# Reordering the prologue of an encoder-layer kernel: column vectors first, row tiles in their own buffers

## Chip, cores, metric

The kernel runs on one core of one Trainium2 chip. The metric is the device time of one execution in microseconds, lower is better. Times of one engine are those of the hardware profile.

## The reference

One layer of a hybrid encoder over x of 2048 x 1024 float32 (weights float32):

```
x    = layer_norm(x, ln_in_g, ln_in_b)
proj = x @ w_in + b_in              # a 512 | gate 512 | q 512 | k 128 | v 128
conv = silu(layer_norm(depthwise_conv31(a * sigmoid(gate))))
attn = sliding-window attention of 8 q heads over 2 kv heads, window 128, with sinks
x    = layer_norm(ALPHA * x + concat(conv, attn) @ w_out + b_out)
x    = layer_norm(ALPHA * x + HierMoE(x))   # 32 experts, 2 per token
```

## The kernel before

All engines are programmed by hand, each with its own instruction order and with semaphores between them. The front part walks over four chunks of 512 rows (`c`), each made of four row tiles of 128 (`j`). The rest is routing, 32 experts and the final layer norm; the change touches it only in the semaphores of the final loads.

The prologue (chunk 0) is what matters here:

- SyncE loads row tiles `j` 0 and 1 of x into the two halves of `xt`. Then it issues 20 small loads, all counted on one semaphore `ld_small`: five broadcasts of a 1024-vector to 128 partitions (512 KB each), smaller broadcasts, the router weights `wr`, and last the column vectors: gains and biases as rows `vrow`, the conv weights `wrow`, and the attention sinks in two loads. Then come four raw weight tiles (`load_raw`, 512 KB each, of 14), x tile 2, and so on.
- TensorE waits for `ld_small` (L1085), transposes the vectors into bank `OB`; ScalarE copies them to `cols`. All per-channel gains and biases of ScalarE are columns of it.
- Per row tile: VectorE takes the statistics and scales (`ln1`, L1622) with a reciprocal root from GpSimd (`rstd`, L580). TensorE makes eight transposes into the two banks `TP` (`x_transposes`, L707). ScalarE applies gain and bias in place and writes a rounded copy `xTh` (`xT_evac`, L1216, L1219). VectorE writes the remainder `xTl` (`xT_rest`, L1629). A tile waits for the one before it since all use `TP`.
- GpSimd makes the scaled residual of the row tile in `xb`, two instructions on 128 x 1024 (`residual`, L587, L589), and SyncE stores it (`store_res`, L377); the next residual waits for this store. `ag_b` and `ab_b`, its operands, are first folded by VectorE (L1946, L1947).
- Weight tiles: ScalarE casts a raw tile to its high part in one of four ring slots (`tile_high`, L1228), VectorE writes the rest (`tile_rest`, L1636), SyncE stores both for later chunks (`store_tile`) and loads the next raw tile. TensorE projects 14 tiles of 24 matmuls (L725; the v tile L750). A ring slot is free again when TensorE has used the tile four before.
- VectorE interleaves the 124 conv taps of the chunk (L1681, L1684) with the weight rests in a written order, then does `ln1` of the first two row tiles of chunk 1, whose loads SyncE issues after those of `w_out`, then more taps, then the evacuation of v (L1700), and after it the first attention period. TensorE's channel mean (L817) waits for the last tap.

Of the kernel before, what the change touches and what calls it, by code (L numbers as in the profile page):

```python
# [25 lines left out]
ALU = mybir.AluOpType  # L26
# [39 lines left out]
def build(nc, x, ln_in_g, ln_in_b, w_in, b_in, w_dw, ln_conv_g, ln_conv_b, sinks, w_out, b_out,  # L66
          ln_mix_g, ln_mix_b, w_rg, b_rg, w_re, b_re, w1, w3, w2, ln_ffn_g, ln_ffn_b, out):
    ctx = ExitStack()
    with ctx:
# [80 lines left out]
        mix = (acc, mixc)  # L150
        ag_b = stage("ag_b", [P, D])
# [84 lines left out]
        def carve(t, sizes):  # L236
# [36 lines left out]
        HT = OB  # L273

        S = {n: sem(n) for n in (
            "passed", "c_ident", "c_tri", "c_ones", "c_fold", "c_halo", "c_vhalo", "cols_tr", "cols_in",
# [15 lines left out]
        x_in = [sem(f"x_in{i}") for i in range(2)]  # L292
        r_in = [sem(f"r_in{i}") for i in range(NRT)]
# [4 lines left out]
        f_in = [sem(f"f_in{i}") for i in range(NT)]  # L298
# [48 lines left out]
        ]  # L347
        at_row = 0
        for vec in (ln_in_g, ln_in_b, b_in0[0:2 * CONV], b_in0[K0:V0], ln_conv_g[0], ln_conv_b[0]):
            n = vec.shape[0] // P  # L350
            SMALL.append((vrow[at_row:at_row + n, :], vec.rearrange("(k p) -> k p", p=P)))
            at_row += n

        SMALL.append((vrow[at_row:at_row + GQ, :].rearrange("g (a d) -> g a d", a=NKV),
                      b_in0[Q0:K0].rearrange("(a g d) -> g a d", a=NKV, g=GQ)))
        SMALL.append((wrow, w_dw0))
        for g in range(2):
            SMALL.append((sink_b[g * AC:(g + 1) * AC, :],
                          sinks[0].rearrange("(a c g) -> a g c", a=1, g=2)[:, g, :].broadcast_to([AC, GQ])))
        NSMALL = len(SMALL)  # L360
# [5 lines left out]
        def _(sp):  # L366
# [6 lines left out]

            def store_res(c, j):
# [4 lines left out]
            def load_res(c, j):  # L379
                n = 4 * c + j  # L380
                sp.wait_ge(S["xb_out"], 16 * (n + 1))
# [13 lines left out]
            for t, src in SMALL:  # L395
                sp.dma_start(t, src, allow_slow_non_contiguous=True).then_inc(S["ld_small"], 16)
# [31 lines left out]
            for n in range(NRAW):  # L428
                load_raw(n)
            load_x(0, 2)  # L430
            store_res(0, 0)
            store_tile(0)
            load_raw(NRAW)
            store_res(0, 1)
            load_x(0, 3)
            for n in range(1, NW):
                store_tile(n)
                if n + NRAW < NW:
                    load_raw(n + NRAW)
                if n == 3:  # L440
                    store_res(0, 2)
                    store_res(0, 3)
# [10 lines left out]
            def period(c):  # L453
                if c == 0:
                    load_x(1, 0)
                    load_x(1, 1)
                else:
# [88 lines left out]
            for t in range(NT):  # L546
                sp.dma_start(fin[:, t, :], sum_t[t]).then_inc(f_in[t], 16)
# [7 lines left out]
        def _(pool):  # L555
# [18 lines left out]
            pool.wait_ge(S["ld_small"], 16 * NSMALL)  # L574
            pool.wait_ge(S["c_fold"], 2)

# [5 lines left out]
            def residual(c, j):  # L582
# [4 lines left out]
                pool.tensor_tensor(xb[:, :], xt[:, j % 2, :], ag_b[:, :], ALU.mult).then_inc(S["xb_st"], 1)  # L587
# [14 lines left out]
            for j in range(TT):  # L602
                ln1_rstd(0, j)
                residual(0, j)
# [97 lines left out]
        def _(pe):  # L702
            def x_transposes(c, j):
                pe.wait_ge(S["ln1_done"], 4 * c + j + 1)
                for h in range(2):
                    for k in range(4):
                        m = pe.transpose(TP[h][:, k * P:(k + 1) * P],  # L707
                                         xt[:, j % 2, (4 * h + k) * P:(4 * h + k + 1) * P], ident[:, :])
# [376 lines left out]
            pe.wait_ge(S["ld_small"], 16 * NSMALL)  # L1085
# [5 lines left out]
            for j in range(TT):  # L1091
                if j:
                    pe.wait_ge(S["xT_ready"], 2 * j)
# [13 lines left out]
            first_period()  # L1107
            pe.wait_ge(S["ld_wout"], 16 * (CT + NKV))
# [97 lines left out]
        def _(act):  # L1206
            def xT_evac(c, j):
# [3 lines left out]
                for h in range(2):  # L1211
                    act.wait_ge(S["xtr_done"], 2 * (4 * c + j) + h + 1)
                    for k in range(4):
                        kk = 4 * h + k
                        t = TP[h][:, k * P:(k + 1) * P]
# [4 lines left out]
                             TP[h][:, :].rearrange("p (k n) -> p k n", k=4)).then_inc(S["xh_ready"], 1)  # L1220
# [254 lines left out]
            act.wait_ge(S["ld_small"], 16 * NSMALL)  # L1475
# [111 lines left out]
            def total(t):  # L1587
                act.wait_ge(f_in[t], 16)
# [17 lines left out]
        def _(dve):  # L1606
# [8 lines left out]
            def ln1(c, j):  # L1615
                n = 4 * c + j
                t = xt[:, j % 2, :]
# [603 lines left out]
```

## Time and profile before

| | us |
|---|---|
| median of 3 runs | 1963.07 (1962.17 to 1963.26) |
| the profiled execution, its own time | 1963.83 |
| its span | 1962.1 |
| TensorE busy | 1659.6 (85%) |
| VectorE busy | 1329.7 (68%) |
| ScalarE busy | 798.5 (41%) |
| GpSimd busy | 351.0 (18%) |

The span is what the profile's rows cover; the execution's own time is 1.7 us more. PE is TensorE, DVE VectorE, ACT ScalarE, POOL GpSimd, SPq SyncE's queue of DMA issues. Starts are counted from the span's start. An arrow in brackets names what ended an engine's wait.

### The profile page before, as it was taken

How to read it: one execution, taken by the hardware profiler on the slowest of the kernel's cores; microseconds unless marked ns; L12 is line 12 of the kernel's file. 1: busy time of each engine (PE TensorE's matmuls, PEld its weight loads, DVE VectorE, ACT ScalarE, POOL GpSimd, SP SyncE). 2: the span in 40 equal slices, each digit the busy share in tenths (PEclk: the TensorE clock that was granted, in tenths of full speed). 3: DMA queues.
4: the chain of work that ended last, by engine and by line, in shares of the span. 5: the costliest groups of instructions: out<-in, count | busy, mean ns of one | idle time of the engine just before them, and what ended most of it. 6: DMA issues, size and time to landing. Idle time of an engine off the chain costs nothing.

```text
span 1962.1 us, 23063 instructions
## 1 busy us (share of the span) xinstructions
PE 1659.6 (85%) x7569; PEld 1282.4 (65%) x7570; DVE 1329.7 (68%) x1780; ACT 798.5 (41%) x1374; POOL 351.0 (18%) x333
## 2 busy tenths in 40 slices
PE   1791599999999899689559999999999999999940
PEld 0681478457855675464347888888888887888830
DVE  3468969895969685723469845774574698574947
ACT  2312332423242231131037734663463577364735
POOL 2202202200211000000023221221222121222125
PEclk9995699998999799769779999999999999999975
DMA  6873224324431334021419976887685999678965
GB/s 194 262 246 129 82 94 157 120 86 149 151 129 65 126 143 150 33 76 54 171 53 334 343 219 187 291 308 232 183 290 174 353 369 380 207 259 288 360 202 231
DMA packets 145867, 386.46 MB, mean 197 GB/s; under 512 B 17486, under 2 KB 27887, under 8 KB 138638
## 3 DMA queue, kind: packets, MB, share of 16 engines
q1 hardware_dynamic: 131662, 334.31, 46.8%
q0 software_dynamic: 14144, 51.39, 10.9%
q8 instruction: 33, 0.54, 0.1%
q14 instruction: 28, 0.23, 0.0%
HBM read 312.27 MB, written 73.40 MB: 197 GB/s over the span
## 4 chain that ended last, share of the span: by engine, by line
PE 65%; DVE 16%; DMA 7%; issue 5%; POOL 3%; ACT 3%; SPq 1%; POOLq 0%; DVEq 0%; ACTq 0%
PE bank L725 12%; PE bank L1153 8%; DVE big L1684 8%; PE bank L1155 8%; PE bank L1154 8%; PE bank L796 6%; DMA arena<-in_w_dram 5%; PE bank L1170 4%; PE bank L1168 4%; PE bank L1169 4%; PE bank L1134 2%; PE bank L750 2%; PE bank L811 1%; PE bank L817 1%; POOL rs L580 1%
## 5 line engine op out<-in xcount | busy, mean ns | idle before, releaser
L1684 DVE SCALAR_TENSOR_TENSOR big<-big,cols 128x512 f32<-128x512 f32 x480 | 358.9, 803 | 3.2
L2119 DVE TENSOR_TENSOR rest<-arena,high 128x1024 fp32r<-128x1024 f32 x256 | 300.1, 1219 | 54.6 <-ACT high L1526 54.2
L1153 PE MATMUL bank<-high,xeh 128*128 128x512 f32 x768 | 305.4, 398 | 13.8 <-DVE xel L2111 13.8
L1155 PE MATMUL bank<-high,xel 128*128 128x512 f32 x768 | 300.6, 391 | 0.0
L1154 PE MATMUL bank<-rest,xeh 128*128 128x512 f32 x768 | 300.3, 391 | 0.0
L1526 ACT CAST high<-arena 128x1024 fp32r<-128x1024 f32 x256 | 253.5, 1053 | 81.0 <-DVE big L2098 38.4
L725 PE MATMUL bank<-xTh,ring 128*128 128x512 f32 x832 | 271.9, 402 | 5.1 <-DVE xTl L1629 5.1
L796 PE MATMUL bank<-arena,big 128*128 128x512 f32 x512 | 233.1, 610 | 1.6 <-ACT big L1301 1.6
L725 PEld LDWEIGHTS bank<-xTh,ring 128*128 128x128 f32 x832 | 160.8, 193 | 45.3 <-DVE xTl L1629 5.8
L1153 PEld LDWEIGHTS bank<-high,xeh 128*128 128x128 f32 x768 | 145.0, 189 | 44.8 <-issue 16.0
L796 PEld LDWEIGHTS bank<-arena,big 128*128 128x128 f32 x512 | 97.6, 195 | 117.1 <-issue 115.3
L725 PE MATMUL bank<-xTl,ring 128*128 128x512 f32 x416 | 165.5, 398 | 0.0
L1155 PEld LDWEIGHTS bank<-high,xel 128*128 128x128 f32 x768 | 145.0, 189 | 31.2
L1154 PEld LDWEIGHTS bank<-rest,xeh 128*128 128x128 f32 x768 | 145.3, 189 | 29.1
L580 POOL TENSOR_TENSOR rs<-ve,mhalf 128x1 f32<-128x1 f32 x32 | 33.1, 1033 | 695.0 <-DVE ve L1644 422.0
L1168 PE MATMUL bank<-high_w,heh 128*128 128x512 f32 x384 | 154.3, 402 | 3.3 <-DVE rest L2163 3.3
L2163 DVE TENSOR_TENSOR rest<-arena,high_w 128x1024 fp32r<-128x1024 f32 x128 | 148.1, 1219 | 6.1 <-ACT high_w L1569 6.1
L1170 PE MATMUL bank<-high_w,hel 128*128 128x512 f32 x384 | 150.8, 393 | 0.0
L1169 PE MATMUL bank<-rest,heh 128*128 128x512 f32 x384 | 150.4, 392 | 0.0
L1569 ACT CAST high_w<-arena 128x1024 fp32r<-128x1024 f32 x128 | 124.8, 1055 | 2.7 <-DMA arena<-in_w_dram 2.7
L2137 DVE TENSOR_TENSOR big<-big,bank 128x512 f32<-128x512 f32 x48 | 32.8, 684 | 123.5 <-PE bank L1155 123.5
L656 POOL DMA_INDIRECT big<-x_d,idx x50 | 51.2, 1024 | 320.8 <-PE bank L1134 314.5
(206 smaller groups left out, 2347.8 us busy)
## 6 DMA issues: line engine op xcount, KB each, us to landing
arena<-in_w_dram SPq DMA_DIRECT2D x96, 2048.0 KB, 14.9
ring<-wi_d SPq DMA_DIRECT2D x42, 1024.0 KB, 4.8
wi_d<-ring SPq DMA_DIRECT2D x14, 1024.0 KB, 5.2
big<-in_x_dram SPq DMA_DIRECT2D x16, 512.0 KB, 4.9
res_d<-big SPq DMA_DIRECT2D x16, 512.0 KB, 3.0
arena<-res_d SPq DMA_DIRECT2D x16, 512.0 KB, 5.6
x_d<-arena SPq DMA_DIRECT2D x16, 512.0 KB, 2.7
sum_d<-arena SPq DMA_DIRECT2D x16, 512.0 KB, 3.6
```

Of the source, the lines that this page charges most:

```text
L725: m = pe.matmul(dst, w[:, a, :], b_[:, k, :], start=(k == 0 and j == 0), stop=(k == KD - 1 and j == 2))
L796: m = pe.matmul(PR[i % 4][:, :], mt[:, k % CT, j * P:(j + 1) * P], wout[:, k, n * 512:(n + 1) * 512], start=(k == 0), stop=(k == KD - 1))
L1153: pe.matmul(dst[:, :], xeh[:, k, :], wh13[s][w][:, k, :], start=(k == 0), stop=False)
L1154: pe.matmul(dst[:, :], xeh[:, k, :], wl[s][w][:, k, :], start=False, stop=False)
L1155: m = pe.matmul(dst[:, :], xel[:, k, :], wh13[s][w][:, k, :], start=False, stop=(k == KD - 1))
L1168: pe.matmul(YB[n][:, :], heh[:, f, :], wh2[:, f, c0], start=(f == 0), stop=False)
L1169: pe.matmul(YB[n][:, :], heh[:, f, :], wl[s][2][:, f, c0], start=False, stop=False)
L1170: m = pe.matmul(YB[n][:, :], hel[:, f, :], wh2[:, f, c0], start=False, stop=(f == KE - 1))
L1526: act.copy(wh13[s][w][:, 2 * q:2 * q + 2, :], we[s][w][:, 2 * q:2 * q + 2, :])\
L1684: m = dve.scalar_tensor_tensor(mix[c % 2][:, ct, :], u[:, ct, k:k + T], w, mix[c % 2][:, ct, :], ALU.mult, ALU.add)
L2119: dve.tensor_tensor(wl[s][w][:, k2, :], we[s][w][:, k2, :], f32(wh13[s][w][:, k2, :]), ALU.subtract)\
L2163: dve.tensor_tensor(wl[s][2][:, q, :], we[s][2][:, q, :], f32(wh2[:, q, :]), ALU.subtract)\
```

## The change

- The small loads are split. The ten broadcasts and router weights stay in `SMALL`; the loads of rows and sinks are `ROWS`, with a semaphore of their own, and are issued right after x tiles 0 and 1. Then come raw weight tile 0, x tile 2, raw 1, x tile 3, raw 2 and 3, and only then `SMALL`.
- x tiles 2 and 3 of chunk 0 go into two slots of `rt` (free then), and the four row tiles use four different pairs of PSUM banks.
- GpSimd does the four reciprocal roots first and the four residuals after VectorE's folding, which now stands after weight rest 5.
- Residual stores stand behind weight tiles 4 to 7 in SyncE's order, and the two x loads of chunk 1 behind weight tile 8, ahead of the `w_out` loads.
- The final loads use eight semaphores instead of sixteen; loads 8 to 15 wait for loads 0 to 7.

```
+        def x_tile(c, j):
+            return rt[:, j - 2, :] if c == 0 and j >= 2 else xt[:, j % 2, :]
+        XB0 = (TP, bank[2:4], bank[4:6], bank[6:8])
+        def x_banks(c, j):
+            return XB0[j] if c == 0 else TP
...
@@ SyncE
-            for t, src in SMALL:
-                sp.dma_start(t, src, allow_slow_non_contiguous=True).then_inc(S["ld_small"], 16)
+            for t, src in ROWS:
+                sp.dma_start(t, src, allow_slow_non_contiguous=True).then_inc(S["ld_rows"], 16)
...
-            for n in range(NRAW):
-                load_raw(n)
-            load_x(0, 2)
-            store_res(0, 0)
-            store_tile(0)
-            load_raw(NRAW)
-            store_res(0, 1)
-            load_x(0, 3)
-            for n in range(1, NW):
-                store_tile(n)
+            load_raw(0)
+            load_x0(2)
+            load_raw(1)
+            load_x0(3)
+            load_raw(2)
+            load_raw(3)
+            for t, src in SMALL:
+                sp.dma_start(t, src, allow_slow_non_contiguous=True).then_inc(S["ld_small"], 16)
+            for n in range(NW):
                 if n + NRAW < NW:
                     load_raw(n + NRAW)
-                if n == 3:
-                    store_res(0, 2)
-                    store_res(0, 3)
+                store_tile(n)
+                if 4 <= n < 4 + TT:
+                    store_res(0, n - 4)
+                if n == 8:
+                    load_x(1, 0)
+                    load_x(1, 1)
...
             for t in range(NT):
-                sp.dma_start(fin[:, t, :], sum_t[t]).then_inc(f_in[t], 16)
+                if t >= NT // 2:
+                    sp.wait_ge(f_in[t - NT // 2], 16)
+                sp.dma_start(fin[:, t, :], sum_t[t]).then_inc(f_in[t % (NT // 2)], 16)
@@ GpSimd
-            pool.wait_ge(S["ld_small"], 16 * NSMALL)
-            pool.wait_ge(S["c_fold"], 2)
...
             for j in range(TT):
                 ln1_rstd(0, j)
+            pool.wait_ge(S["c_fold"], 2)
+            for j in range(TT):
                 residual(0, j)
@@ TensorE
-            pe.wait_ge(S["ld_small"], 16 * NSMALL)
+            pe.wait_ge(S["ld_rows"], 16 * NROWS)
...
             for j in range(TT):
-                if j:
-                    pe.wait_ge(S["xT_ready"], 2 * j)
+                if j == TT - 1:
+                    pe.wait_ge(S["cols_in"], 1)
                 x_transposes(0, j)
...
             first_period()
+            pe.wait_ge(S["ld_small"], 16 * NSMALL)
             pe.wait_ge(S["ld_wout"], 16 * (CT + NKV))
@@ VectorE
+            dve.wait_ge(S["c_halo"], 2)
+            ln1(0, 0)
+            ln1(0, 1)
+            xT_rest(0, 0)
+            tile_rest(0)
+            ln1(0, 2)
+            xT_rest(0, 1)
+            tile_rest(1)
+            ln1(0, 3)
+            xT_rest(0, 2)
+            tile_rest(2)
+            xT_rest(0, 3)
+            tile_rest(3)
+            dve.wait_ge(S["cols_in"], 1)
+            tile_rest(4)
+            tile_rest(5)
             dve.wait_ge(S["ld_small"], 16 * NSMALL)
+            dve.wait_ge(S["ld_rows"], 16 * NROWS)
 
             dve.tensor_scalar(ag_b[:, :], ag_b[:, :], ALPHA, None, ALU.mult).then_inc(S["c_fold"], 1)
             dve.scalar_tensor_tensor(ab_b[:, :], ab_b[:, :], ALPHA, xb[:, :], ALU.mult, ALU.add)\
                .then_inc(S["c_fold"], 1)
-            dve.wait_ge(S["c_halo"], 2)
-            ln1(0, 0)
-            ln1(0, 1)
-            for j in range(TT):
-                if j >= 2:
-                    ln1(0, j)
-                tile_rest(j)
-                xT_rest(0, j)
-            dve.wait_ge(S["cols_in"], 1)
-            tile_rest(4)
-            tile_rest(5)
             glu(0, 0)
```

## Rows read from the trace of the kernel before

**Rows 1.** The page's 40 slices (busy tenths), TensorE.
```profile
PE   1791599999999899689559999999999999999940
```

**Rows 2.** The chain that ended last, 0 to 180 us (start, length, what).
```profile
17.19 7.82 DMA sink_b<-in_sinks_dram
...
63.38 56.79 PE bank L725 x240
...
130.24 16.87 DMA big<-in_x_dram
...
158.81 17.42 DVE big L1684 x20
```

**Rows 3.** Timeline of TensorE, 186 to 248 us (start, length, engine, line).
```profile
186.04 1.97 PE L707 MATMUL bank<-ident,big 128*128 128x128 f32 x8 [33.58 <-DVE xTl L1629]
...
247.38 6.05 PE L817 MATMUL bank<-big,cmean 128*128 128x512 f32 x8 [5.66 <-DVE big L1684]
```

**Rows 4.** Timeline, DMA issues of SyncE, 0 to 18 us.
```profile
0.84 0.86 SPq L372 DMA_DIRECT2D big<-in_x_dram  x2
...
14.18 0.28 SPq L396 DMA_DIRECT2D big<-in_ln_in_b_dram  x1
```

**Rows 5.** Stretches: busy us of five engines, TensorE's granted clock, DMA share, GB/s.
```profile
4.00:5.00 1.00, 0.00 (x0) 0.00 (x0) 0.00 (x0) 0.00 (x0) 0.00 (x0) 1.00 0.93 373
...
22.00:23.00 1.00, 0.00 (x0) 0.00 (x0) 0.00 (x0) 0.00 (x0) 0.00 (x0) 1.00 0.05 0
23.00:24.00 1.00, 0.00 (x0) 0.00 (x0) 0.00 (x0) 0.00 (x0) 0.00 (x0) 1.00 0.70 198
...
82.19:121.85 39.66, 39.66 (x177) 32.84 (x176) 33.03 (x43) 10.66 (x12) 0.00 (x0) 1.00 0.86 264
```

**Rows 6.** Timeline, one round of the row-tile loop and its ends.
```profile
27.73 1.05 ACT L1228 CAST ring<-big 128x1024 fp32r<-128x1024 f32 x1
...
44.65 1.28 DVE L1610 BATCH_NORM_STATS2 bst<-big 128x6 f32<-128x512 f32 x2
...
47.13 0.81 DVE L1622 TENSOR_SCALAR big<-big,mv,rs 128x1024 f32<-128x1024 f32 x1 [0.66 <-POOL rs L580]
...
48.09 1.94 PE L707 MATMUL bank<-ident,big 128*128 128x128 f32 x8 [7.35 <-DVE big L1622]
...
49.22 1.48 ACT L1216 ACTIVATE bank<-bank,cols 128x128 f32<-128x128 f32 x4 [4.26 <-PE bank L707]
...
53.20 1.05 ACT L1228 CAST ring<-big 128x1024 fp32r<-128x1024 f32 x1
...
62.63 0.69 DVE L1629 TENSOR_TENSOR xTl<-bank,xTh 128x512 fp32r<-128x512 f32 x1 [1.31 <-ACT xTh L1219]
```

**Rows 7.** Timeline of VectorE: the folding's second instruction, the first GLU, bn_stats of chunk 1.
```profile
25.64 1.22 DVE L1947 SCALAR_TENSOR_TENSOR big<-big 128x1024 f32<-128x1024 f32 x1
...
82.19 0.75 DVE L1656 SCALAR_TENSOR_TENSOR big<-bank,cols,big 128x512 f32<-128x512 f32 x1 [2.64 <-PE bank L725]
...
147.12 1.29 DVE L1610 BATCH_NORM_STATS2 bst<-big 128x6 f32<-128x512 f32 x2 [12.12 <-DMA big<-in_x_dram]
```

**Rows 8.** Timeline, VectorE and GpSimd: a residual beside taps, and taps alone.
```profile
152.78 2.34 POOL L587 TENSOR_TENSOR big<-big 128x1024 f32<-128x1024 f32 x1
...
152.85 2.82 DVE L1622 TENSOR_SCALAR big<-big,mv,rs 128x1024 f32<-128x1024 f32 x1 [0.66 <-POOL rs L580]
...
155.20 2.67 POOL L589 TENSOR_TENSOR big<-big 128x1024 f32<-128x1024 f32 x1
...
155.59 2.82 DVE L1684 SCALAR_TENSOR_TENSOR big<-big,cols 128x512 f32<-128x512 f32 x1
...
227.89 5.38 DVE L1684 SCALAR_TENSOR_TENSOR big<-big,cols 128x512 f32<-128x512 f32 x8
```

**Rows 9.** Residual stores of L377, 0 to 200 us: from issue to landing.
```profile
DMA to landing us min/median/max: 2.8/2.9/7.1
```

**Rows 10.** Timeline of ScalarE in the final layer norm, its second tile.
```profile
1902.93 1.06 ACT L1589 ACTIVATE big<-arena 128x1024 f32<-128x1024 f32 x1 [0.41 <-DMA arena<-sum_d]
```

More of the change, by code:

```diff
@@ L292, in build @@
         x_in = [sem(f"x_in{i}") for i in range(2)]
+        x0_in = [sem(f"x0_in{i}") for i in range(2)]
         r_in = [sem(f"r_in{i}") for i in range(NRT)]
@@ L297, in build @@
         w2_in = [sem(f"w2_in{i}") for i in range(2)]
-        f_in = [sem(f"f_in{i}") for i in range(NT)]
+        f_in = [sem(f"f_in{i}") for i in range(NT // 2)]
         def at(t, i):
@@ L347, in build @@
         ]
+        ROWS = []
         at_row = 0
@@ L350, in build @@
             n = vec.shape[0] // P
-            SMALL.append((vrow[at_row:at_row + n, :], vec.rearrange("(k p) -> k p", p=P)))
+            ROWS.append((vrow[at_row:at_row + n, :], vec.rearrange("(k p) -> k p", p=P)))
             at_row += n
-        SMALL.append((vrow[at_row:at_row + GQ, :].rearrange("g (a d) -> g a d", a=NKV),
-                      b_in0[Q0:K0].rearrange("(a g d) -> g a d", a=NKV, g=GQ)))
-        SMALL.append((wrow, w_dw0))
+        ROWS.append((vrow[at_row:at_row + GQ, :].rearrange("g (a d) -> g a d", a=NKV),
+                     b_in0[Q0:K0].rearrange("(a g d) -> g a d", a=NKV, g=GQ)))
+        ROWS.append((wrow, w_dw0))
         for g in range(2):
-            SMALL.append((sink_b[g * AC:(g + 1) * AC, :],
+            ROWS.append((sink_b[g * AC:(g + 1) * AC, :],
                           sinks[0].rearrange("(a c g) -> a g c", a=1, g=2)[:, g, :].broadcast_to([AC, GQ])))
-        NSMALL = len(SMALL)
+        NSMALL, NROWS = len(SMALL), len(ROWS)
         block = ctx.enter_context(nc.Block())
@@ L372, in load_x, with load_x0 @@
                 sp.dma_start(xt[:, j % 2, :], x_d[n]).then_inc(x_in[j % 2], 16)
+            def load_x0(j):
+                sp.dma_start(x_tile(0, j), x_d[j]).then_inc(x0_in[j - 2], 16)
             def store_res(c, j):
@@ L380, in load_res @@
                 n = 4 * c + j
-                sp.wait_ge(S["xb_out"], 16 * (n + 1))
+                sp.wait_ge(S["xb_out"], 16 * max(n + 1, TT))
                 if n >= NRT:
@@ L453, in period @@
             def period(c):
[L454 to L457, printed above, removed]
+                if c:
                     for j in range(NRT):
@@ L1587, in total @@
             def total(t):
-                act.wait_ge(f_in[t], 16)
+                act.wait_ge(f_in[t % (NT // 2)], 16 * (t // (NT // 2) + 1))
                 act.activation(junk[:, t % 2, :], fin[:, t, :], ACT.Identity, accum_out=sums[:, t:t + 1]).then_inc(S["f_sum"], 1)
@@ L1616, in ln1 @@
                 n = 4 * c + j
-                t = xt[:, j % 2, :]
-                dve.wait_ge(x_in[j % 2], 16 * (2 * c + j // 2 + 1))
+                t = x_tile(c, j)
+                if c == 0 and j >= 2:
+                    dve.wait_ge(x0_in[j - 2], 16)
+                else:
+                    dve.wait_ge(x_in[j % 2], 16 * (2 * c + j // 2 if c else 1))
                 statistics(t, "ln1_st", 3, n, 0)
```

16 lines of the change are left out of this document (8 added, 8 removed).

## The prediction

> **What bounds the kernel now.** I read the page's 40 slices first, then the chain that ended last, the timeline of the first 250 us by engine, and the table of stretches. In the slices TensorE is at nine tenths in nearly all of the span; the poor ones near the start are slices 1, 4 and 5, that is 0 to 49 and 147 to 245 us [rows 1]. The change touches only the first 150 us (and one array of semaphores at the very end), so it can be worth something only if the stretch up to about 250 us is a chain whose start it moves. It is. The chain goes over the landing of the last small load at 25.0 us, through four row tiles, to the first projection matmul at 63.38 us; later it lies in the load of the next chunk's x and in the conv taps on VectorE [rows 2]. TensorE then waits for the last tap before the channel mean at 247.38 us [rows 3], and from there on the rest follows in fixed order. What is saved ahead of 247.4 us should be saved at the end.
>
> **Part 1, the column vectors come first.** TensorE's transposes of the vectors wait for one semaphore of all 20 small loads. The last of them, the second half of the sinks, is issued at 17.19 us and lands 7.82 us later, at 25.0 [rows 2]. Ahead of it in the queue lie five 512 KB broadcasts and the router weights. In the new order SyncE issues two x tiles (to 1.70 us), then ten row loads. Eight of these were issued between 14.18 and 17.19, in 3.0 us [rows 4]; with some 0.3 for the ninth, the tenth goes out at 5.1. With the same 7.8 us it lands at 12.9; I take 13.0. Bounds: at best it lands as fast as the nearest undisturbed transfer, a residual store with 2.9 us [rows 9], at 8.0. At worst the row loads do nothing until the x bulk is through, at about 5.0 (DMA still moves 373 GB/s from 4 to 5 us), and then need all of 14.18 to 25.01 us, so 15.8 [rows 4, 5]. I take the value that keeps the same last transfer with the same neighbours. Gain 12.0, bounds 9.3 to 17.
>
> The first raw weight tile goes behind the rows, as before. Its data began to move at about 23.1 us, two before the sinks landed [rows 5], and ScalarE's first cast at 27.73 needed no wait for it. The same offset holds in the new order, so data move from 11.1. Raw 0, x tile 2, raw 1, x tile 3, raw 2 and 3 are 3.1 MB; even at the 198 GB/s of the stretch from 23 us [rows 5] each is there before it is asked for (raw 0 and x tile 2 by 17, asked for at 15.7 and 22.5; raw 0 alone by 14; the last by 27, asked for at 31).
>
> **Part 2, four row tiles without handshakes.** From landing to first projection the old kernel takes 63.38 - 25.01 = 38.4 us. Tiles share two x buffers and one pair of PSUM banks, so each is a closed loop of 9.3 us: first half of the transposes 1.1, ScalarE 4.0, VectorE's rest 0.7, then statistics and scaling of the next tile 3.4; TensorE waits 7.35 and ScalarE 4.26 in each [rows 6]. With own buffers and banks ScalarE alone should set the pace: 1.0 for a weight cast and 4.0 for its row tile. Counted from the landing R: 2.7 to the first cast (25.01 to 27.73 [rows 2, 6]: vector transposes, table load, copy), 4 x 5.0 = 20.0, late statistics, and 0.8 from the last ScalarE half to the first matmul (62.63 to 63.38 [rows 2, 6]). Late statistics: VectorE's order is rest of row tile 0, weight rest 0, statistics of row tile 2. ScalarE leaves tile 0 at R + 7.7; VectorE adds 0.7, 1.1 and 3.4, TensorE 1.2: tile 2 is ready at R + 14.1, and ScalarE could take it at R + 13.7. In the same way tile 3 comes 0.7 late. Together 1.1. The sum is 24.6, bounds 23.5 (nothing late) and 27 (each late by double). TensorE starts projecting at 13.0 + 24.6 = 37.6 us: 25.8 us gained in parts 1 and 2.
>
> **Part 3, x of the next chunk.** VectorE sits idle for 12.12 us before bn_stats of chunk 1, whose load is issued at 130.24 behind the w_out loads and lands 16.9 later [rows 2, 7]. The change issues it after weight tile 8's store. By part 4 that is about 53 us after the first projection matmul, while VectorE asks for it at about 81; a landing as slow as 16.9 would still be covered by 11 us. Gain 12.1. The w_out loads now come after it, and TensorE needs them only in the next period, a cover of over 100 us.
>
> **Part 4, what it costs.** The four residuals now run on GpSimd only after VectorE has folded the gains, 18 us after the first projection matmul (from here on s+18). Its second folding instruction took 1.22 us and its first, with one input less, is no longer: at most 2.44, inside the 2.64 us that VectorE waits before its first GLU [rows 7]. But from there on VectorE runs conv taps and weight rests from SBUF. Where a residual ran beside such work, the scaling took 2.82 instead of 0.81 and one tap 2.82 instead of 0.67 [rows 6, 8]: 4.1 us for its two instructions. The 20 taps after it took 17.42, where 0.67 each makes 13.4: again 4.0 for the next residual [rows 2, 8]. Four residuals cost 16.3. Against that, VectorE has 39.66 - 33.03 = 6.6 us of idle between s+18.8 and s+58.5, where it waits for weight tiles [rows 5], and a late VectorE no longer waits there. Going through its order tile by tile I get it 3 us late after the first residual, 4 at weight rest 8, 8 at 10, and 9.5 after 13. So 9.5 us are lost; bounds 0 and 16.3.
>
> A rule of the Trainium skill, page "SBUF — State Buffer", section "SBUF: two separate sides", puts it in general: VectorE with two SBUF inputs and a GpSimd instruction that reads SBUF exclude each other for the whole instruction. By it a GpSimd instruction could hold VectorE for its full length; with 2.34 and 2.67 us [rows 8] that would be 20.0 for the four residuals where the rows give 16.3, and a sum 3.7 us worse.
>
> SyncE's queue also stops at the first residual store until s+23, and raw loads 9 to 12 stand behind residual stores 0 to 3. A round is 5.2 us on GpSimd and 2.9 us (up to 7.1) for the store [rows 8, 9], 9.5 with a tap or a queued load before it. So raw 12 is issued at about s+53 instead of s+33 and lands at about s+60; VectorE, late by then, asks for it at s+63, and TensorE wants it at s+67.7 (7.85 us for the first tile, 5.44 for each other; ten took 56.79 [rows 2]). Covered, but only just: with rounds of 12 us it costs 5 more. The first q tile waits for the third GLU, some 4 us on TensorE, covered by the 33.58 us that it waits later [rows 3].
>
> The final loads share eight semaphores now, so at most eight are outstanding. ScalarE waits 0.41 us for the second tile and for none after it [rows 10]: nothing lost. The two new waits for the remaining small loads (VectorE before the folding, TensorE before w_out) should be met long before: all of 7 MB are in by about 35 us, the first of the two is reached at 54.
>
> **Sum.** -25.8 - 12.1 + 9.5 = -28.4. Against the profiled execution's own 1963.83 this gives 1935.4; that execution is 0.8 above the median of the runs, so 1935.
>
> **Rivals.**
> 1. The residuals are absorbed: their instructions fall into VectorE's waits for weight tiles. Lateness 2 to 4, time about 1929. For it: 6.6 us of such waits. Against: VectorE is busy 83% of that stretch already, and what is late has no wait left.
> 2. Data are late: the row vectors land at 18 or later, or ScalarE waits for raw tiles, or the rounds take 12 us. One of these gives 5 to 8 us, about 1942. For it: between 22 and 23 us DMA stood at 0.05 with only the sinks under way [rows 5], so what holds them is not understood. Against: they keep their place relative to the other rows.
> 3. Not faster: the rounds in SyncE's queue starve the ring. VectorE reaches the rest of weight tile 12 at s+33+3T for a round T; its lateness is then 3T - 20 and eats the 37.9 us gained once T passes 19.3. At T = 21 it is 43 us, time 1969. Traced are 5.2 + 2.9 to 7.1, far from it.
> 4. The gain vanishes because TensorE is the bound in the attention period that follows. Time 1963. TensorE waits there for VectorE for 33.58 us at one place [rows 3], so it has room for all of it.
>
> **Numbers.** Forecast 0.57, rival 1 0.19, rival 2 0.19, rival 3 0.03, rival 4 0.02. The forecast's own range is 1930 to 1940. To leave out no more than 2 in 10 it takes in rivals 1 and 2, with the bounds of the landing (-5.0, +2.8) and of the residuals (-9.5, +6.8), not all at once: 1924 to 1945. A difference of 0.2%, 3.9 us, is about what a measurement of this kernel can tell from no change. Faster 0.95, same 0.02, slower 0.03.
>
> **What would show it.** Vector transposes at 13 us; first projection matmul at 37 to 39; ScalarE with no wait over 1 us between its first cast and there; no DMA wait ahead of bn_stats of chunk 1; taps of 2.7 us beside GpSimd between s+18 and s+55; the channel mean 28 to 29 us earlier than 247.38 [rows 3]. I am wrong if the rows land after 16, if a weight tile makes VectorE wait over 3 us, or if the shift at the channel mean is not the shift at the end.

## The result, and the profile after

| | before | after |
|---|---|---|
| median of 4 runs, us | 1963.16 (1962.17 to 1965.66) | 1935.02 (1933.05 to 1936.27) |
| profiled execution, own time, us | 1963.83 | 1934.88 |
| its span, us | 1962.1 | 1933.2 |

The changed kernel takes 28.1 us less, 1.5%: the ratio of the times is 0.9852, its 95% interval 0.9836 to 0.9867.

The slices of TensorE after, which answer to [rows 1], with the line of the span and the busy times of the same page:

```profile
span 1933.2 us, 23060 instructions
PE 1660.4 (86%) x7569; PEld 1282.8 (66%) x7570; DVE 1344.3 (70%) x1780; ACT 798.8 (41%) x1374; POOL 358.8 (19%) x333
PE   3873899989998998789279999999999999999940
```

TensorE is busy as long as before; slices 1, 4 and 5 are better filled. VectorE is busy 14.6 us longer (1344.3 against 1329.7): the same instructions, some of them held up.

Rows of TensorE and ScalarE up to the first projection matmul, and SyncE's issue of the sinks, answer to [rows 2], [rows 4] and [rows 6] (start, duration, engine, line, operation; idle before and releaser in brackets):

```profile
4.39 1.39 SPq L410 DMA_DIRECT2D sink_b<-in_sinks_dram  x2
13.54 0.29 PE L1100 MATMUL bank<-ident,big 37*128 37x37 f32 x1 [13.54 <-DMA sink_b<-in_sinks_dram]
16.10 1.05 ACT L1243 CAST ring<-big 128x1024 fp32r<-128x1024 f32 x1
27.42 1.48 ACT L1231 ACTIVATE bank<-bank,cols 128x128 f32<-128x128 f32 x4 [0.40 <-PE bank L721]
33.02 1.48 ACT L1231 ACTIVATE bank<-bank,cols 128x128 f32<-128x128 f32 x4 [0.57 <-PE bank L721]
37.89 0.79 PE L739 MATMUL bank<-xTh,ring 128*128 128x512 f32 x1 [4.05 <-DVE xTl L1646]
```

The rows land at 13.54 instead of 25.01. From there ScalarE has only two waits, 0.40 and 0.57, where each row tile cost it 4.26 before [rows 6]; they are the late statistics of tiles 2 and 3. The first projection matmul starts at 37.89 instead of 63.38.

From here the next chunk's x and the taps (timeline of VectorE after, answering to [rows 7] and [rows 8]):

```profile
58.37 1.62 DVE L1654 TENSOR_TENSOR ring<-big,ring 128x1024 fp32r<-128x1024 f32 x1 [0.29 <-ACT ring L1243]
59.92 2.62 DVE L1699 TENSOR_SCALAR big<-big,cols 128x512 f32<-128x512 f32 x1
66.61 7.28 DVE L1702 SCALAR_TENSOR_TENSOR big<-big,cols 128x512 f32<-128x512 f32 x4
74.94 7.93 DVE L1702 SCALAR_TENSOR_TENSOR big<-big,cols 128x512 f32<-128x512 f32 x5
...
119.24 1.28 DVE L1624 BATCH_NORM_STATS2 bst<-big 128x6 f32<-128x512 f32 x2
...
130.92 17.49 DVE L1702 SCALAR_TENSOR_TENSOR big<-big,cols 128x512 f32<-128x512 f32 x20
```

The statistics of chunk 1 have no bracket: the wait of 12.12 is gone. The taps at 66.61 take 7.28 for four where an undisturbed one takes 0.67 to 0.78: two of them were held for 2 us each (2.82 and 2.78 in the chain). GpSimd stands beside them (its timeline; L599 and L601 are the two instructions of a residual):

```profile
56.51 2.41 POOL L599 TENSOR_TENSOR big<-big 128x1024 f32<-128x1024 f32 x1 [25.60 <-DVE big L1982]
58.99 3.26 POOL L601 TENSOR_TENSOR big<-big 128x1024 f32<-128x1024 f32 x1
65.79 3.16 POOL L599 TENSOR_TENSOR big<-big 128x1024 f32<-128x1024 f32 x1 [3.55 <-DMA res_d<-big]
...
133.55 2.95 POOL L599 TENSOR_TENSOR big<-big 128x1024 f32<-128x1024 f32 x1 [3.50 <-DMA res_d<-big]
```

TensorE up to the channel mean (timeline after, answering to [rows 3]):

```profile
91.94 0.79 PE L739 MATMUL bank<-xTh,ring 128*128 128x512 f32 x1 [7.53 <-DVE big L1674]
158.23 1.97 PE L721 MATMUL bank<-ident,big 128*128 128x128 f32 x8 [24.99 <-DVE xTl L1646]
219.56 5.72 PE L831 MATMUL bank<-big,cmean 128*128 128x512 f32 x7 [5.59 <-DVE big L1702]
```

(The view ends at 225 us and shows seven of the eight matmuls of the channel mean.) TensorE now waits 7.53 us ahead of the first q tile, and its long wait before chunk 1's transposes shrank from 33.58 to 24.99. The channel mean starts at 219.56, 27.8 us earlier. The difference at the end of the span is 28.9: chunks 1 to 3 up to the routing gave 3.2 more, and the rest took 2.1 back.

Of the 3.2 us 3.1 lie in two groups of 24 projection matmuls of chunk 2 (chains of before, then of after; the same source line is L725 there and L739 here):

```profile
472.40 7.96 PE bank L725 x24
504.64 7.07 PE bank L725 x24
```

```profile
444.57 6.45 PE bank L739 x24
475.31 5.49 PE bank L739 x24
```

The clock granted to TensorE in them is 0.69 and 0.76 before and 0.86 and 1.00 after (1.00 is its upper level, 2.4 GHz; 0.50 the lower, 1.2 GHz). In a repeat of the changed kernel the two groups take 7.90 and 7.07 us, as in the kernel before, so these 3.1 us aren't the change's. Of the 2.1 us taken back, 1.0 lie in the experts and 1.1 in the final part; the repeat has 0.1 and -0.2 there. Over all the traces below the stretch from the channel mean to the routing varied from 718.6 to 722.8 us.

### The profile page after: what moved, and what is told of

Same layout as the page of the kernel before. It is cut to its first block, busy times and chain, and to the rows that moved or that the text cites. A ratio compares the mean times of both kernels' runs of the same rounds, so it can differ in the third digit from the quotient of the medians.

```text
span 1933.2 us, 23060 instructions
## 1 busy us (share of the span) xinstructions
PE 1660.4 (86%) x7569; PEld 1282.8 (66%) x7570; DVE 1344.3 (70%) x1780; ACT 798.8 (41%) x1374; POOL 358.8 (19%) x333
## 3 DMA queue, kind: packets, MB, share of 16 engines
q1 hardware_dynamic: 131662, 334.31, 47.3%
q0 software_dynamic: 14144, 51.39, 11.1%
## 4 chain that ended last, share of the span: by engine, by line
PE 64%; DVE 18%; DMA 7%; issue 5%; POOL 3%; ACT 3%; SPq 0%; POOLq 0%; DVEq 0%; ACTq 0%
PE bank L739 11%; DVE big L1702 10%; PE bank L1168 8%; PE bank L1170 8%; PE bank L1169 8%; PE bank L810 6%; DMA arena<-in_w_dram 6%; PE bank L1185 4%; PE bank L1184 4%; PE bank L1183 4%; PE bank L1149 2%; PE bank L764 2%; PE bank L825 1%; PE bank L831 1%; POOL rs L592 1%
## 5 line engine op out<-in xcount | busy, mean ns | idle before, releaser
L1702 DVE SCALAR_TENSOR_TENSOR big<-big,cols 128x512 f32<-128x512 f32 x480 | 371.3, 831 | 3.2
L739 PE MATMUL bank<-xTh,ring 128*128 128x512 f32 x832 | 271.4, 402 | 12.6 <-DVE big L1674 7.5
L739 PEld LDWEIGHTS bank<-xTh,ring 128*128 128x128 f32 x832 | 160.2, 193 | 52.9 <-DVE big L1674 8.0
L739 PE MATMUL bank<-xTl,ring 128*128 128x512 f32 x416 | 165.0, 397 | 0.0
```

Source lines behind the costliest of these rows:

```text
L739: m = pe.matmul(dst, w[:, a, :], b_[:, k, :], start=(k == 0 and j == 0), stop=(k == KD - 1 and j == 2))
L1702: m = dve.scalar_tensor_tensor(mix[c % 2][:, ct, :], u[:, ct, k:k + T], w, mix[c % 2][:, ct, :], ALU.mult, ALU.add)
```

## Experiments

Landmarks used below, in us of the profiled execution: the rows' landing, the first projection matmul s, the end of VectorE's rest of weight tile 13 counted from s (lateness against the kernel before, where it is s+59.7), the statistics of chunk 1, and TensorE's channel mean, which starts at the last tap. The last column is the median of all executions.

| kernel | rows | s | rest 13 | statistics | channel mean | median (95% interval of the ratio) |
|---|---|---|---|---|---|---|
| before | 25.01 | 63.38 | +59.7 | 147.12 | 247.38 | 1963.2 |
| changed | 13.54 | 37.89 | +69.5 | 119.24 | 219.56 | 1935.02 (0.9836 to 0.9867) |
| the same again | 13.52 | 37.87 | +69.5 | 119.21 | 216.84 | 1935.81 (0.9847 to 0.9878) |
| u1 broadcasts first | 24.35 | 48.71 | +70.8 | 131.36 | 231.67 | 1945.56 (0.9888 to 0.9924) |
| u2 shared banks | 13.48 | 39.95 | +70.8 | 122.58 | 222.89 | 1937.95 (0.9852 to 0.9885) |
| u3 x of chunk 1 late | 14.26 | 38.61 | +69.7 | 131.85 | 232.13 | 1946.16 (0.9900 to 0.9933) |
| u4 no residual arithmetic | 14.42 | 38.77 | +59.0 | 109.62 | 209.94 | 1945.32 (0.9881 to 0.9921) |
| u5 stores from GpSimd | 13.46 | 37.81 | +68.5 | 118.15 | 215.78 | 1934.30 (0.9840 to 0.9871) |
| u6 residual doubled | 13.48 | 37.82 | +80.6 | 130.28 | 227.85 | 1945.77 (0.9885 to 0.9915) |
| v1 sinks last | 9.97 | 34.33 | +69.7 | 115.90 | 216.23 | 1933.48 (0.9828 to 0.9855) |
| v1b sinks in one piece | 9.64 | 33.98 | +70.7 | 116.49 | 216.81 | 1932.22, one execution |
| v2 early folding | 13.45 | 37.81 | +60.2 | 109.90 | 210.25 | 1926.72 (0.9796 to 0.9823) |
| v3 both | 9.27 | 33.64 | +63.0 | 108.49 | 208.86 | 1920.73 (0.9771 to 0.9797) |
| v4 conv weights first | 10.01 | 34.38 | +65.0 | 111.21 | 211.58 | 1924.06 (0.9783 to 0.9810) |

Ratios are to the kernel before, which ran beside each at 1962.8 to 1963.4. Two spreads bear on all that follows. The rows land between 13.45 and 14.42 in the eight traces that issue them alike. And from the statistics of chunk 1 to the channel mean it is 100.3 us in eleven of the fourteen traces and 97.6 in three (the repeat, u5, u6); what differs there is told at the end.

### u1: the broadcasts first again

```
-            for t, src in ROWS: ...          # ahead of raw weight tile 0
             ...
             for t, src in SMALL: ...
+            for t, src in ROWS: ...          # and SMALL ahead of it, both before raw 0
```

> The changed kernel with the issue order of the small loads undone: broadcasts and router weights first, then rows and sinks, then the raw tiles; everything else as changed. Theory (the landing of the rows is one term of 11.5 us, 25.0 against 13.5, and adds to the others): rows land at 25 us, the first projection matmul comes 24.4 us later, at 49.4, and the time is 11.5 above the changed kernel, about 1946.5. Rival (ScalarE's four row tiles hide part of a late landing, since raw tiles and x are early): less than 8 above it.

Measured: s moved by 10.8 and the time by 10.5. The row that shows it:

```profile
24.35 0.29 PE L1100 MATMUL bank<-ident,big 37*128 37x37 f32 x1 [24.35 <-DMA sink_b<-in_sinks_dram]
```

The first projection starts 24.36 us after it, as it does after 13.54 in the changed kernel (24.35). So the order of the loads is worth the move of this landing, to within 0.3 at the end, and the 24.4 us of the four row tiles stand by themselves. In between it is less exact: the channel mean moved by 12.1, as VectorE waits 1.44 us for ScalarE before rest 12, where the changed kernel has no wait (u2, v1b and v4 have one of 1.40 to 1.48 too).

### u2: the row tiles share a pair of banks

```
-            return XB0[j] if c == 0 else TP
+            return TP
...
-                if j == TT - 1:
-                    pe.wait_ge(S["cols_in"], 1)
+                if j:
+                    pe.wait_ge(S["xT_ready"], 2 * j)
```

> The changed kernel with one pair of PSUM banks for all four row tiles again, and TensorE's wait for the remainder of the tile before; own buffers, the new VectorE order and the load order stay. Theory (of the 13 us saved between landing and first projection most comes from statistics made ahead and from reciprocal roots no longer queued behind residuals; the banks alone are only the hand-over remainder 0.7 + transposes 1.1 per tile, half of it hidden by the weight cast): first projection about 2.3 us later, at 40.2, time about 1937.3. Rival (the shared banks were the loop): 10 or more us later, about 1946.

Measured: s at 39.95, 2.1 later, time 2.9 later, though its interval overlaps that of the changed kernel. Of the 14 us that part 2 gave (38.37 to 24.35 from landing to s), two hang on the banks, with the rest of the change in place. The other twelve are left to the buffers and the order, and these weren't tried apart: with x tiles 2 and 3 in slots of their own, statistics no longer wait for the tile before, and the reciprocal roots no longer stand behind residuals on GpSimd, where VectorE once waited 3.64 us for one.

### u3: x of chunk 1 behind the w_out loads

```
-                if n == 8:
-                    load_x(1, 0)
-                    load_x(1, 1)
...
+                if c == 0:
+                    load_x(1, 0)
+                    load_x(1, 1)
```

> The changed kernel with the two x loads of chunk 1 issued behind the w_out loads again. Theory (that load was a wait of its own, independent of the prologue): they are issued at about 117 us, land 17 later at 134, VectorE asks at 119.2 and waits about 14.6; time about 1949. Rival (VectorE is late enough through the residuals that the wait is mostly gone): wait under 8 us, time under 1943.

The row that shows it:

```profile
131.85 1.29 DVE L1624 BATCH_NORM_STATS2 bst<-big 128x6 f32<-128x512 f32 x2 [11.62 <-DMA big<-in_x_dram]
```

Measured: the wait is back with 11.62 us, 3.0 less than expected, and the time is 11.1 above the changed kernel. The loads went out at 115.57, earlier than I had counted, and landed 16.3 us later, close to 16.87 of [rows 2]. The mechanism of part 3 is shown: the wait is the late issue, and nearly its full length comes back at the end.

### u4: no residual arithmetic in chunk 0

This kernel leaves out the two GpSimd instructions of each residual of chunk 0, so what `xb` happens to hold is stored as the residual of the first 512 rows.

```
+                if c == 0:
+                    pool.sem_inc(S["xb_st"], 1)
+                    pool.sem_inc(S["xb_ready"], 1)
+                else:
                     pool.tensor_tensor(xb[:, :], x_tile(c, j), ag_b[:, :], ALU.mult)...
```

> The changed kernel without the arithmetic of the four residuals of chunk 0 on GpSimd (its two instructions per row tile are left out, so what is stored as residual is not the residual; the stores and all waits stay). Theory (VectorE's lateness of 9.8 us after weight rest 13 comes from GpSimd excluding VectorE from SBUF, about 4 us a residual): no tap over 0.8 us there, weight rest 13 ends at about s+60 again, first q tile without a wait on TensorE, time 9.8 lower, about 1925. Rival (VectorE's slots there are set by weight tiles and TensorE, the lateness is mostly absorbed): less than 4 us gained.

VectorE's timeline of u4 in the place of the slowed taps:

```profile
64.52 3.11 DVE L1707 SCALAR_TENSOR_TENSOR big<-big,cols 128x512 f32<-128x512 f32 x4
70.49 3.90 DVE L1707 SCALAR_TENSOR_TENSOR big<-big,cols 128x512 f32<-128x512 f32 x5
```

Four taps take 3.11 instead of 7.28, weight rest 13 ends at s+59.0, and the channel mean comes 9.6 us earlier. So the lateness of 9.8 is the residuals' whole doing, and it reaches the last tap. The time, though, is 10 us longer than that of the changed kernel. Behind the start of the routing alone it takes 16.8 us more: other values in the first 512 rows are routed otherwise, and the experts need one block more. The scatter of expert outputs among the groups of GpSimd's instructions, the changed kernel first (count, then busy us and mean ns):

```profile
L684 POOL DMA_INDIRECT sum_d<-big,ids x48 | 86.6, 1804 | 39.4 <-POOL ids L682 39.4
```

```profile
L689 POOL DMA_INDIRECT sum_d<-big,ids x49 | 85.3, 1741 | 40.2 <-POOL ids L687 40.2
```

One block is worth some 18.5 us (an estimate: the 48 blocks of the changed kernel take 886 us). Another 4.2 us are lost between the channel mean and the routing, most of them at a lower granted clock, 0.83 instead of 1.00 in the 20 us from 229.94 on. The expected time of 1925 was missed for these reasons, and the time of u4 can't be compared. Up to the last tap it can.

### u5: the residual stores leave SyncE's queue

GpSimd issues the stores of chunk 0 itself and waits for them, so nothing in SyncE's queue waits for a residual.

```
-                if 4 <= n < 4 + TT:
-                    store_res(0, n - 4)
...
+                    pool.wait_ge(S["xb_ready"], n + 1)
+                    pool.dma_start(res_d[n], xb[:, :]).then_inc(S["xb_out0"], 16)
+                    pool.wait_ge(S["xb_out0"], 16 * (n + 1))
+                    pool.sem_inc(S["xb_out"], 16)
```

> The changed kernel with the four residual stores of chunk 0 issued by GpSimd itself instead of SyncE, so that no raw weight load or tile store stands behind a residual; the residuals' arithmetic stays beside the conv taps. Theory (exclusion, not the queue, makes VectorE late): VectorE is as late as before within 2 us, taps of 2.8 us remain, time 1933 to 1936; ScalarE's waits of 4.9 and 7.8 us for tile stores go. Rival (the stopped queue of SyncE makes it late): VectorE's lateness falls from 9.8 to under 4, time under 1930.

ScalarE's waits for stored tiles, first in the changed kernel, then here (line waited, releaser: total, times, longest, up to 110 us):

```profile
ACT ring L1243 <- DMA wi_d<-ring: 12.7, 2, 7.7
```

```profile
ACT ring L1246 <- DMA wi_d<-ring: 2.5, 1, 2.5
```

ScalarE's waits of 12.7 us for stored tiles fall to 2.5, though its other waits on that line grow from 8.3 to 16.5, so it gains only 2.0 in all. Rest 13 is 1.0 earlier and the time within the spread. VectorE is held beside GpSimd as before: it is busy for 48.8 us up to rest 13, against 48.5 in the changed kernel and 34.3 in the kernel before. What VectorE loses in part 4 is the exclusion, not the queue.

### u6: one residual instruction issued twice

```
+                if c == 0:
+                    pool.tensor_tensor(xb, x_tile(c, j), ag_b, ALU.mult)   # once more, then a wait for it
```

> The changed kernel with the first of the two residual instructions of each row tile of chunk 0 issued twice on GpSimd (the same product twice, so the result is the same). Theory (each GpSimd instruction beside VectorE's taps costs VectorE its own length less one gap, 2.0 us, and no idle is left there): weight rest 13 ends 8 us later than s+69.5, at about s+77.5, and the time is 8 higher, about 1943. Rival (VectorE's lateness comes from when weight tiles are in): at most 3 us more.

Rest 13 is at s+80.6, 11.1 later than in the changed kernel, and the time 10.8 longer; expected were 8. The rounds of SyncE's residual stores became 11.8, 12.7 and 12.5 us, and with them new waits appeared on VectorE:

```profile
110.56 1.23 DVE L1657 TENSOR_TENSOR ring<-big,ring 128x1024 fp32r<-128x1024 f32 x1 [2.41 <-ACT ring L1246]
117.21 1.23 DVE L1657 TENSOR_TENSOR ring<-big,ring 128x1024 fp32r<-128x1024 f32 x1 [2.12 <-ACT ring L1246]
```

Those two, less the wait of 0.90 that the changed kernel has there, are 3.6 us. Four doubled instructions at the 2 us each that GpSimd's instructions took from VectorE are 8; the two add up to 11.6, near the 11.1. Once the rounds are about 12 us, the queue has a price too. (At the channel mean u6 is 8.3 us behind the changed kernel and 11.0 behind its repeat, with which it shares the 97.6 us named above.)

### v1 and v1b: the sinks out of the way

v1 moves the two loads of the sinks to the end of `SMALL`. v1b keeps their place but reads each partition's four sinks as one piece of 16 bytes instead of four pieces of 4 bytes. It puts the heads in another order, so what comes after the first 50 us isn't compared.

```
v1   -                ROWS.append((sink_b[g * AC:(g + 1) * AC, :],
     +                SMALL.append((sink_b[g * AC:(g + 1) * AC, :],
v1b  -   "(a c g) -> a g c"
     +   "(a g c) -> a g c"
```

> The changed kernel with the two sinks loads moved from the rows to the end of the broadcasts and router weights; TensorE's vector transposes no longer wait for them. Theory (the sinks, single values of 4 bytes, are what the landing at 13.5 waits for: the column rows before them move by 8 to 9 us): rows land at 8 to 9 us, the first projection matmul at 33 to 34, time about 1931. Rival (any small load so early lands only at 13): landing unchanged, time 1935. Rival (the pipeline is then held by the first raw tile or x tile 2): landing early but first projection over 35.

> The changed kernel with the sinks read as four neighbouring values per partition instead of every second one (which leaves out the right order of heads, so attention and routing differ and only the first 50 us are compared): 128 pieces of 16 bytes instead of 512 of 4. Theory (the number of single pieces is what holds the landing): rows land at 9 to 10.5 us instead of 13.5. Rival (any such broadcast needs its 8 us): landing unchanged.

TensorE's first transpose, v1 and v1b:

```profile
9.97 0.29 PE L1100 MATMUL bank<-ident,big 37*128 37x37 f32 x1 [9.97 <-DMA big<-in_w_dw_dram]
```

```profile
9.64 0.29 PE L1100 MATMUL bank<-ident,big 37*128 37x37 f32 x1 [9.64 <-DMA sink_b<-in_sinks_dram]
```

Both give 3.6 to 3.9 us at the landing. In v1b the two loads have their old place and their old 2 KB, and only the number of pieces fell, from 512 to 128; the page counts 384 DMA packets fewer for the whole run (131278 instead of 131662 in the queue of SyncE). So the time is in the pieces. The Trainium skill, page "DMA: Bandwidth & Descriptors", section "Rules for kernel authors", says that a last dimension that isn't contiguous becomes one descriptor per element and should be made contiguous; v1b agrees with it, with the 384 packets and 3.9 us. v1's channel mean is 3.3 earlier than the changed kernel's, though only 0.6 earlier than in the repeat of it. Its time, 1.5 to 2.3 us below the two medians of the changed kernel, can't be told from it by the intervals, and the 1931 expected wasn't reached. In the traces the 3.3 us are gone one chunk later: the channel mean of chunk 1 starts at 410.58 and 410.62. In the 20 us from 236.23 on TensorE's granted clock is 0.83 in v1, and 1.00 in the changed kernel's from 239.56 on.

### v2: the folding ahead of weight rest 4

VectorE folds the gains before weight rests 4 and 5, so that the residuals begin 15.8 us earlier (at 40.70 instead of 56.51), and SyncE's residual stores move up by one tile.

```
+            # wait for ld_small, then the two folding instructions
             dve.wait_ge(S["cols_in"], 1)
             tile_rest(4)
             tile_rest(5)
-            # wait for ld_small, then the two folding instructions
...
-                if 4 <= n < 4 + TT:
-                    store_res(0, n - 4)
+                if 3 <= n < 3 + TT:
+                    store_res(0, n - 3)
```

> The changed kernel with VectorE's folding of the gains moved ahead of weight rest 4, where VectorE waits 9.1 and 4.1 us, and the residual stores each one weight tile earlier in SyncE's order. Theory (two of the four residuals then run in VectorE's idle time at s+2 to s+15 and cost nothing): lateness after weight rest 13 falls from 9.8 to about 3, time about 1928. Rival (the remaining small loads are not in by 39 us and VectorE waits for them): lateness unchanged or worse, time 1935 or more.

VectorE's waits for weight tiles in this kernel, and the starts of the first two residuals on GpSimd:

```profile
46.62 1.23 DVE L1654 TENSOR_TENSOR ring<-big,ring 128x1024 fp32r<-128x1024 f32 x1 [5.99 <-ACT ring L1243]
51.99 1.33 DVE L1654 TENSOR_TENSOR ring<-big,ring 128x1024 fp32r<-128x1024 f32 x1 [4.14 <-ACT ring L1243]
```

```profile
40.70 2.40 POOL L599 TENSOR_TENSOR big<-big 128x1024 f32<-128x1024 f32 x1 [9.89 <-DVE big L1979]
49.81 2.42 POOL L599 TENSOR_TENSOR big<-big 128x1024 f32<-128x1024 f32 x1 [4.23 <-DMA res_d<-big]
```

The waits of 5.99 and 4.14 us, and one of 2.54 after them, lie beside the first two residuals: an engine that waits loses nothing to an exclusion. The other two residuals still run beside taps. They make VectorE 4.6 us late at weight rest 8, and after them it works on where it would have waited, which takes that up again: the lateness at weight rest 13 is 0.5 instead of 9.8, better than expected, and the time is 8.3 us below the changed kernel.

### v3: v1 and v2 together

> The changed kernel with both edits, sinks last and folding ahead of weight rest 4. Theory (the two are independent terms, 3.6 us and 9.3 us): first projection at 34.3, weight rest 13 ends at s+60, channel mean at about 207, time about 1923. Rival (the remaining small loads, now asked for at 35 us and with the sinks behind them, are late): VectorE waits for them ahead of the folding, gain under 9 in all.

Measured: 1920.73, the fastest of all, 42 us below the kernel before and 14 below the changed one. The gains add up at s (-4.3), but rest 13 is at s+63.0, 2.8 later than in v2. GpSimd's timeline shows why:

```profile
50.97 2.40 POOL L599 TENSOR_TENSOR big<-big 128x1024 f32<-128x1024 f32 x1 [9.60 <-DMA res_d<-big]
```

The second residual waits 9.60 us for the store of the first, where others wait 3.5 (4.23 in v2), so it and those after it run later, beside more taps. The remaining small loads aren't what holds this store: VectorE folds only once they have all landed, here at 34.63, and the store goes out at 41.40. What the trace shows is that the DMA engines are busy throughout (share 1.00 to 1.13 from 41.4 to 49 us), with three weight tiles of 1 MB being stored since 28.4. The last of these went out 4.0 us before the residual's store, in v2 6.3 us. Which transfers hold it wasn't tried.

The time gained 14.3 us on the changed kernel where the channel mean gained 10.7. Most of the rest lies in the experts, which took 3.1 us less in this trace and which no edit touches.

### v4: v3 with the conv weights ahead of x

```
             load of wrow (the conv weights), then
             load_x(0, 0)
             load_x(0, 1)
```

> The kernel with both edits and the conv weights (62 KB on 31 partitions, the load that the vector transposes wait for last, at 9.97) issued ahead of the x tiles. Theory (they are last because they go over few partitions, about 2.4 us of transfer): rows land at about 8.5, first projection 1.4 us earlier, at 33.0. Rival (x tiles then come later by as much and the statistics of tile 0 set the start): first projection unchanged or later.

Measured: rows at 10.01 instead of 9.27, and s 0.7 later, where 1.4 earlier was expected. The 0.7 itself means little, as v1 with the rows of v3 landed at 9.97. The last to land is now a row of `b_in`; the statistics of x tile 0 start at 7.24 instead of 4.27. My theory, that the conv weights are slow by themselves, is wrong: in v1, v1b, v3 and v4 the last of the row loads lands at 9.3 to 10.0 us, whether it is the conv weights, the sinks in one piece or a row of `b_in`. What holds them there stays open.

## Why the prediction was right, and where it was off

**Part 1.** Forecast 13.0 for the landing, measured 13.54. The reason I gave (the same last transfer keeps its 7.8 us) holds in the number: the chain after has this piece with 8.23. I had carried the 7.8 us over without knowing what they are made of, so that they held is in part luck. u1 confirms that landing and gain go together. v1 and v1b show that 3.6 to 3.9 of them are the 4-byte pieces of the sinks. DMA moved nothing from 9 to 11 us in the changed kernel (stretches; the numbers after the length are busy times and counts of each engine, then granted clock, DMA share, GB/s):

```profile
9.00:10.00 1.00, 0.00 (x0) 0.00 (x0) 0.30 (x2) 0.00 (x0) 0.55 (x1) 1.00 0.03 0
10.00:11.00 1.00, 0.00 (x0) 0.00 (x0) 0.81 (x1) 0.00 (x0) 0.00 (x0) 1.00 0.04 0
11.00:12.00 1.00, 0.00 (x0) 0.00 (x0) 0.00 (x0) 0.00 (x0) 0.00 (x0) 1.00 0.56 154
```

So rival 2's objection, that what holds the sinks is unknown, was just, though its time didn't come about.

**Part 2.** Forecast 24.6 from landing to first projection, measured 24.35. Late statistics were 0.40 + 0.57 = 0.97 against 1.1. Parts 1 and 2 gave 25.5 against 25.8. No raw tile was waited for.

**Part 3.** Forecast -12.1, and the wait of 12.12 is gone. The loads went out at 91.39, s+53.5 (forecast s+53), and the statistics ran at s+81.4 (forecast 81). u3 brings the wait back.

**Part 4.** The net loss was 9.8 us against 9.5, but not by my steps:

- The exclusion cost 14.3, not 16.3 (VectorE is busy 48.5 us from its first GLU to rest 13, against 34.3 before). The first instruction of the first residual (56.51 to 58.92) lay beside VectorE's GLU instruction at 57.33, which reads PSUM too and wasn't held (0.75), and the start of a weight rest that lost only 0.40 (1.62 instead of 1.22). I had put it all beside taps.
- Of the 6.6 us of idle 5.1 were absorbed, where my 9.5 needed 6.8; 1.5 are left up to rest 13. And the first GLU came at s+19.4 instead of s+18.8. So 14.3 + 0.6 - 5.1 = 9.8: the cost was 2.0 too high in the forecast and what is absorbed 1.7, and that the two cancelled is luck.
- The lateness was no smooth rise. I forecast 3, 4, 8 and 9.5 us; it was 2.3 at rest 7, 4.6 at 8, 8.2 at 9, 12.3 at 10, and fell back to 9.8 at 12 and 13, as VectorE worked on without the waits that the kernel before has there.
- I called the wait for the first q tile some 4 us and covered. It was 7.53, and it wasn't fully covered: as TensorE freed its ring slots later, VectorE, though 9.8 us late, waited for weight tile 13, 0.90 us, as the kernel before does. The wait in VectorE's timeline, and the chain of after up to 235 us, which goes over it:

```profile
106.17 1.22 DVE L1654 TENSOR_TENSOR ring<-big,ring 128x1024 fp32r<-128x1024 f32 x1 [0.90 <-ACT ring L1243]
```

```profile
37.89 15.54 PE bank L739 x56
91.94 12.55 PE bank L739 x48
107.39 11.93 DVE big L1702 x18
219.56 6.15 PE bank L831 x8
```

So "covered" is a step that failed, at a price of at most 0.9.

- The rounds in SyncE's queue were 9.5, 9.0 and 8.6 us against 9.5, and raw 12 went out at s+51.9 against s+53. That 12 us would cost 5 more was in rival 2; u6 with rounds of 11.8 to 12.7 lost 3 to 4 by it.

The Trainium skill, page "SBUF — State Buffer", section "SBUF: two separate sides", states that a VectorE instruction with two SBUF inputs and a GpSimd instruction that reads SBUF exclude each other for a whole instruction. Priced by the lengths of [rows 8] this made 20.0 for the four residuals; the measured 14.3 is nearer to the 16.3 of the rows, with about 2 us of VectorE for each GpSimd instruction of 2.3 to 3.3. The exclusion itself agrees with the traces: a weight rest (1.22 us alone) that begins when GpSimd's instruction has 0.55, 1.53 or 0.24 us left takes 0.40, 1.39 or 0.10 longer (after at 58.37, v3 at 54.32, v2 at 51.99). GpSimd's own length holds some waiting too: its instruction takes 2.40 beside a waiting VectorE (v2) and up to 3.27 beside a busy one (v3). That the two exclude each other at all, u4 and u6 show from both sides.

**Rivals.** Rival 1 (absorbed, 1929) is what v2 makes of it: lateness 0.5, time 1926.7. In the changed kernel it fails because the residuals come 18.6 us after s, when VectorE has few waits. Rival 3 asked for rounds of 19 us; even u6's were 12.7. Rival 4 (TensorE the bound afterwards) is excluded by u1, u3 and v3: shifts of the channel mean by +12.1, +12.6 and -10.7 came out in the time as +10.5, +11.1 and -14.3. They agree to 1.5 to 3.6 us, the size by which the stretches behind it differ between executions.

**Sum.** -25.5 - 12.1 + 9.8 = -27.8 at the channel mean, where -28.4 was forecast; -28.9 in the profiled execution's own time. The 1.1 between is the 3.2 us up to the routing, nearly all of it granted clock, less the 2.1 behind it. The repeat shows neither, but the 2.7 us of the taps; it is 30.5 us earlier at the channel mean and 31.1 at the end of its span. That this one execution's end lies within 0.5 of the forecast is in part chance.

The final loads were put at nothing. SyncE now takes 14.90 us to issue them instead of 8.92. ScalarE's wait for them is 1.43 once instead of 0.41, and the time from the first final load to the end 64.8 instead of 64.0 us; the repeat of the same kernel had 63.6, so at this size nothing can be told. This part was not isolated.

## What to carry to other kernels

Ahead of a chain, order the loads by who waits for them, and look at the number of pieces of a small load before its bytes. When work that two engines can't do at once is moved, look for the idle of the engine that will be held: the four residuals cost 9.8 us with all of them beside taps, and 0.5 with the first two beside waits for weight tiles and the stores one tile earlier. Check each shift at a landmark behind the changed stretch; here a time alone would have misjudged u4 by 20 us, and v1 can't be told from the changed kernel by it at all.

## What the runs showed of the hardware

- GpSimd can be the one that is held. In the repeat of the unaltered kernel a residual instruction of 2.4 us took 10.30 while VectorE's 20 taps ran at full speed; in the first execution the same pair came out the other way, 17.49 beside 2.95. Both views of the repeat (timelines, VectorE and GpSimd):

```profile
130.87 13.33 DVE L1702 SCALAR_TENSOR_TENSOR big<-big,cols 128x512 f32<-128x512 f32 x20
...
136.10 10.30 POOL L599 TENSOR_TENSOR big<-big 128x1024 f32<-128x1024 f32 x1 [6.10 <-DMA res_d<-big]
```

  The channel mean was 2.7 us earlier in the repeat (216.84). u5 and u6 show the same, with 11.42 and 11.14 us; in all three GpSimd's instruction ends 2.2 us after the last of the 20 taps, as if it had run only then. In these three GpSimd had waited 4.98 to 6.10 us for the store before; in the other eleven traces it had waited 3.07 to 4.32 and took 2.47 to 2.95 us. What decides the side isn't settled by this.
- A GpSimd instruction of 2.3 to 3.3 us takes some 2.0 us from a VectorE instruction with SBUF operands that begins beside it, whatever that one's own length (0.81 becomes 2.85, 0.78 becomes 2.8). One that begins late in it loses what is left of it less 0.15 us. The GLU instruction, which reads PSUM too, lost nothing (0.75 us).
- 512 pieces of 4 bytes delayed a landing by 3.9 us against 128 pieces of 16 bytes of the same 2 KB (13.54 and 9.64 us).
- The same 24 projection matmuls took 5.49 us at a granted clock of 1.00 and 7.07 at 0.76, and which of the two an execution gets differs between executions of one kernel.
